# Slabs 2 to 7 of an encoder layer: rows loaded as 32 by 32 squares, normed and turned on VectorE

**Profiler page.** The page is one execution under the profiler, slowest core; times in us unless marked ns, Lnnn a source line. Parts: engine busy times, 40 slices in busy tenths (PEclk is TensorE's granted clock), DMA queues, the critical chain, the costliest instruction groups (busy, mean ns, idle before and its releaser), DMA issues.

```text
span 716.0 us, 12429 instructions; the slowest of 8 cores (712.5 to 716.0 us)
## 1 busy us (share of the span) xinstructions
PE 693.3 (97%) x5095; PEld 663.7 (93%) x5095; DVE 458.9 (64%) x938; ACT 275.6 (38%) x444; POOL 33.2 (5%) x61
## 2 busy tenths in 40 slices
PE   6999999999999999999999999999999999999993
PEld 3899999999999999999988888889899999999993
DVE  5798676757585874356768776776655555554445
ACT  3655152525242425225344334543643333333220
POOL 1010000000000000020210000000000000000003
PEclk9999999999999999999999999999999999999997
DMA  8862221221213101425888758845257555555401
GB/s 214 235 204 85 64 80 50 81 64 58 69 56 115 56 12 56 138 63 172 177 169 163 143 113 186 224 151 199 66 170 243 177 177 177 184 181 177 166 1 60
DMA packets 67576, 92.64 MB, mean 129 GB/s; under 512 B 34400, under 2 KB 57208, under 8 KB 61632
## 3 DMA queue, kind: packets, MB, share of 16 engines
q1 hardware_dynamic: 65248, 84.69, 41.3%
q10 hardware_dynamic: 2272, 7.16, 3.3%
HBM read 76.72 MB, written 13.15 MB: 126 GB/s over the span
## 4 chain that ended last, share of the span: by engine, by line
PE 88%; DVE 5%; ACT 3%; DMA 1%; issue 1%; POOL 0%; POOLq 0%; ACTq 0%; DVEq 0%
PE psum L868 23%; PE psum L869 23%; PE psum L870 23%; PE psum L1033 6%; PE psum L1014 2%; PE psum L828 2%; PE psum L949 2%; PE psum L1015 2%; PE psum L915 1%; PE psum L932 1%; DMA xb<-in_x_win 1%; PE psum L1155 1%; PE psum L838 1%; DMA w_raw<-in_w_ch 1%; PE psum L1071 1%
## 5 line engine op out<-in xcount | busy, mean ns | idle before, releaser
L2001 DVE TENSOR_TENSOR s_lo<-s_raw,s_hi 128x2048 fp32r<-128x2048 f32 x37 | 84.8, 2292 | 73.1 <-ACT s_hi L1509 72.9
L1509 ACT ACTIVATE s_hi<-s_raw 128x2048 fp32r<-128x2048 f32 x35 | 67.0, 1915 | 112.3 <-PE psum L870 112.3
L868 PE MATMUL psum<-h_hi,s_hi 128*128 128x264 f32 x352 | 100.8, 286 | 0.0
L869 PE MATMUL psum<-h_lo,s_hi 128*128 128x264 f32 x352 | 100.7, 286 | 0.0
L870 PE MATMUL psum<-h_hi,s_lo 128*128 128x264 f32 x352 | 100.4, 285 | 0.0
L868 PE MATMUL psum<-hT_hi,wx_hi 128*128 128x256 f32 (+1 forms) x320 | 94.0, 294 | 1.7 <-DVE hT_lo L1801 1.1
L870 PE MATMUL psum<-hT_hi,wx_lo 128*128 128x256 f32 (+1 forms) x320 | 91.8, 287 | 0.0
L869 PE MATMUL psum<-hT_lo,wx_hi 128*128 128x256 f32 (+1 forms) x320 | 91.8, 287 | 0.0
L868 PE MATMUL psum<-hT_hi,wk_hi 128*128 128x256 f32 (+2 forms) x248 | 74.3, 300 | 0.0
L869 PE MATMUL psum<-hT_lo,wk_hi 128*128 128x256 f32 (+2 forms) x248 | 72.5, 292 | 0.0
L870 PE MATMUL psum<-hT_hi,wk_lo 128*128 128x256 f32 (+2 forms) x248 | 72.5, 292 | 0.0
(11 more groups left out here) (295 smaller groups left out, 1537.6 us busy)
## 6 DMA issues: line engine op xcount, KB each, us to landing
s_raw<-in_w_stream SPq DMA_DIRECT2D x37, 1024.0 KB, 4.9
xb<-in_x_win ACTq DMA_DIRECT2D x13, 512.0 KB, 3.5
w_raw<-in_w_ch SPq DMA_DIRECT2D x10, 512.0 KB, 3.9
kB<-k_hi_ch SPq DMA_DIRECT2D x6, 592.0 KB
kA<-k_hi_ch SPq DMA_DIRECT2D x6, 592.0 KB, 6.8
kA<-k_lo_ch SPq DMA_DIRECT2D x6, 592.0 KB, 8.9
v_heads<-v_stage SPq DMA_DIRECT2D x16, 192.0 KB, 2.4
k_hi_ch<-kst_hi SPq DMA_DIRECT2D x8, 384.0 KB, 2.6
```

The lines of the kernel that those rows point to most:

```text
L868: pe.matmul(out, lhs[0], rhs[0], start=first, stop=False)
L869: pe.matmul(out, lhs[0], rhs[1], start=False, stop=False)
L1509: a.activation(s_hi[u % HR][:, :, :], s_raw[u % RR][:, :, :], ACT.Copy).then_inc(s_hi_done, 1)
L2001: v.tensor_tensor(s_lo[u % HR][:, :, :], s_raw[u % RR][:, :, :], raw_view(s_hi[u % HR][:, :, :]), ALU.subtract).then_inc(s_lo_done, 1)
```

**Timings so far.**

| what | before |
|---|---|
| time, median of 3 (us) | 719.49 (718.87 to 733.26) |
| profiled execution's own time (us) | 717.83 |
| its span on the slowest core; the other cores (us) | 716.0; 712.5 to 714.9 |
| busy in the span: PE, DVE, ACT, POOL | 693.3 (97%), 458.9 (64%), 275.6 (38%), 33.2 (5%) |
| 134 to 168 us, busy: PE, DVE, ACT | 34.00, 23.71, 10.68 |
| 168 to 202 us, busy: PE, DVE, ACT | 34.00, 22.91, 10.57 |
| chain that ended last | PE 88%, DVE 5%, ACT 3%, DMA 1%, issue 1% |
| main DMA queue, whole span | 65248 packets, 84.69 MB, 41.3% of 16 engines |

**Reference program.**

```python
h = (x - mean(x)) * rsqrt(var(x) + 1e-5) * ln_in_g + ln_in_b      # 2048 rows of 1024
proj = h @ w_in                                                  # u, q, k, v, f, z, xbc, dt
... conv over xbc, gates from f and dt, scan, attention over all keys, pooling
y = mixed @ w_out ; h = layer_norm(ALPHA * h + y) ; h = layer_norm(ALPHA * h + swiglu(h))
```

**Patch.** For slabs 2 to 7 the rows are loaded a second time, as squares: partition q*32+i holds, for rows i*8 to i*8+7, the columns of quarter q of each 128. Means and scales of the rows are computed from the row tiles as before, stored to a small DRAM tensor and loaded back in the layout of the squares. VectorE norms the squares, turns them with its 32 by 32 transpose into the place of `hT_lo`, and applies gain and shift as columns; ScalarE makes `hT_hi`, and VectorE `hT_lo` in place. TensorE's transposes of tiles 4 to 15 go away (that of the sample tile stays). The moments of tiles 4 and 5 are taken in slab 0, ahead of its gates; tiles 14 and 15, needed later as residual rows, are normed after the gates of slab 6. The cache keys are loaded to another place, and a few semaphores are merged.

```diff
+NORMED = SLABS * KT
+SQ = 32
+COL_HALVES = (range(0, KT // 2), range(KT // 2, KT))
+SQ_HALVES = (range(0, 4), range(4, 8))
+
+
+H_COUNT = {SAMPLE_T: BLOCK_TILES + 1, TILES - 3: BLOCK_TILES + 2, TILES - 2: BLOCK_TILES + 3}
...
+    row_stats = nc.dram_tensor("row_stats", [SLABS, TPS, P, 2], F32).ap()
...
-    ck = [put(f"cache_k{i}", "raw", i * FOX_W * 4, [P, FOX_W]) for i in range(2)]
+    ck = [put(f"cache_k{i}", "xr", 5 * 336 * 4 + i * FOX_W * 4, [P, FOX_W]) for i in range(2)]
+    hT_raw = put("hT_raw", "hT", KT * 576 * 4, [P, KT, 576])
+    xq = put("x_squares", "raw", 0, [P, SLAB // SQ, KT, SQ])
...
+        def squares_load(s):
+
+            x = t["x_win"][s * SLAB:(s + 1) * SLAB].rearrange("(i r) (k q j) -> q i r k j", i=SQ, q=P // SQ, j=SQ)
+            for q in range(P // SQ):
+                sp.dma_start(xq[q * SQ:(q + 1) * SQ, :, :, :], x[q]).then_inc(squares_in, 16)
+
+        def stats_round(s):
+
+            n = s - BLOCK_SLABS
+            sp.wait_ge(rstd_done, TPS * s + TPS)
+            sp.dma_start(row_stats[s].rearrange("t p c -> p t c"), rm[:, TPS * n:TPS * n + TPS, :]).then_inc(stat_out, 16)
+            sp.wait_ge(stat_out, 16 * (n + 1))
+            if n:
+                sp.wait_ge(turned, 2 * n)
+            for q in range(P // SQ):
+                sp.dma_start(mr[q * SQ:(q + 1) * SQ, :, :],
+                             row_stats[s].rearrange("t p c -> (t p) c").rearrange("(i r) c -> i r c", i=SQ)).then_inc(squares_in, 16)
...
+        squares_load(BLOCK_SLABS)
...
+            if 0 < s < OWN - 1:
+                stats_round(s + 2)
+                squares_load(s + 2)
             for kind, i in slab_groups(s):
                 g = GROUP[s, kind, i]
+                if (s, kind, i) == (0, "v", 1):
+                    stats_round(BLOCK_SLABS)
...
-                if (s, kind, i) == (5, "v", 10):
+                if (s, kind, i) == (OWN - 1, "v", 13):
+                    sp.wait_ge(turned, 2 * (SLABS - BLOCK_SLABS))
                     for u in range(2):
                         w_load(sp, PREFIX_UNITS + u)
...
+            own = moments_at(tile)
+            to = own[0:r, 1:2] if BLOCK_TILES <= tile < SAMPLE_T else rstd[0:r, k:k + 1]
+            g.tensor_tensor(to, own[0:r, 1:2], half[0:r, 0:1], ALU.pow).then_inc(rstd_done, 1)
...
-                pe.wait_ge(h_lo, slab_tiles(s)[-1] + 1 - BLOCK_TILES)
+                pe.wait_ge(block_lo, KT * (s + 1))
...
-                if 0 < s < OWN and pos == 3:
-                    transposes(TPS * (s + 1))
-                if 0 < s < OWN and pos == 6:
-                    transposes(TPS * (s + 1) + 1)
...
+        def cols_high(s, blocks):
+
+            if blocks[0] == 0:
+                act.wait_ge(full, GROUP[(s - 2,) + slab_groups(s - 2)[-1]] + 1)
+            act.wait_ge(scaled, KT * (s - BLOCK_SLABS) + blocks[-1] + 1)
+            a.activation(hT_hi[:, blocks[0]:blocks[-1] + 1, cols_of(s)], hT_raw[:, blocks[0]:blocks[-1] + 1, cols_of(s)],
+                         ACT.Copy).then_inc(block_hi, len(blocks))
...
+                if 0 < s < OWN and pos in (5, 6):
+                    cols_high(s + 1, COL_HALVES[pos - 5])
                 if 0 < s < OWN and pos == 3:
-                    h_high(TPS * (s + 1))
-                if 0 < s < OWN and pos == 6:
-                    h_high(TPS * (s + 1) + 1)
+                    for nt in (TPS * s + 7, TPS * s + 8):
+                        next_rows(nt)
...
+        def squares_normed(s, part):
+
+            n = s - BLOCK_SLABS + 1
+            if part == 0:
+                dve.wait_ge(squares_in, 16 * 2 * (P // SQ) * n)
+            for r in SQ_HALVES[part]:
+                ch.done(v.tensor_scalar(xq[:, r, :, :], xq[:, r, :, :], mr[:, r, 0:1], mr[:, r, 1:2], ALU.subtract, ALU.mult))
+
+        def squares_turned(s):
+
+            dve.wait_ge(full, GROUP[(s - 2,) + slab_groups(s - 2)[-1]] + 1)
+            ch.step(v.tensor_scalar(norm_cols[:, s, :, :], norm_cols[:, SLABS, :, :], real[:, s:s + 1], None, ALU.mult))
+            for part in SQ_HALVES:
+                r0, r1 = part[0], part[-1] + 1
+                v.transpose(hT_raw[:, :, cols_of(s)].rearrange("p k (i r) -> p r k i", i=SQ)[:, r0:r1, :, :], xq[:, r0:r1, :, :]).then_inc(turned, 1)
+
+        def cols_scaled(s):
+
+            dve.wait_ge(turned, 2 * (s - BLOCK_SLABS + 1))
+            for b in range(KT):
+                h = hT_raw[:, b, cols_of(s)]
+                v.tensor_scalar(h, h, norm_cols[:, s, 0, b:b + 1], norm_cols[:, s, 1, b:b + 1], ALU.mult, ALU.add).then_inc(scaled, 1)
+
+        def cols_low(s, blocks):
+
+            b0, b1, c = blocks[0], blocks[-1] + 1, cols_of(s)
+            dve.wait_ge(block_hi, KT * s + b1)
+            dve.wait_ge(scaled, KT * (s - BLOCK_SLABS) + b1)
+            v.tensor_tensor(hT_lo[:, b0:b1, c], hT_raw[:, b0:b1, c], raw_view(hT_hi[:, b0:b1, c]),
+                            ALU.subtract).then_inc(block_lo, len(blocks))
...
-            if 0 < s < OWN:
-                norm_a(TPS * (s + 1))
+            if 1 < s < OWN - 1:
+                norm_moments(TPS * (s + 2))
+                norm_moments(TPS * (s + 2) + 1)
+            if 1 < s < OWN:
+                squares_normed(s + 1, 0)
...
+                if s == 1 and pos == 2:
+                    norm_moments(TPS * (s + 2))
+                    norm_moments(TPS * (s + 2) + 1)
+                if 1 < s < OWN and pos == 2:
+                    squares_normed(s + 1, 1)
+                    squares_turned(s + 1)
...
-                if 0 < s < OWN and pos == 0:
-                    norm_b(TPS * (s + 1))
-                    norm_a(TPS * (s + 1) + 1)
...
-                if 0 < s < OWN and pos == 4:
-                    h_low(TPS * (s + 1))
...
+                if s == 1 and pos == 5:
+                    squares_normed(s + 1, 0)
+                    squares_normed(s + 1, 1)
+                    squares_turned(s + 1)
+                if 0 < s < OWN and pos == 5:
+                    cols_scaled(s + 1)
+                if 0 < s < OWN and pos in (6, 7):
+                    cols_low(s + 1, COL_HALVES[pos - 6])
+                if s == 0 and pos == 8:
+                    norm_moments(BLOCK_TILES)
+                    norm_moments(BLOCK_TILES + 1)
...
+                if s == OWN - 1 and pos == 9:
+                    for tile in (TILES - 3, TILES - 2):
+                        norm_gain(tile)
+                        norm_b(tile)
...
```

More of the change, by code:

```diff
@@ L299, in build @@
     h0 = (put("h0", "cv", 0, [P, KT, SLAB]), put("h1", "xwbt", 0, [P, 5, SLAB]))
-    norm_cols = put("norm_cols", "cv", KT * SLAB * 4, [P, BLOCK_SLABS, 2, KT])
+    norm_cols = put("norm_cols", "cv", KT * SLAB * 4, [P, SLABS + 1, 2, KT])
+    at = KT * SLAB * 4 + (SLABS + 1) * 2 * KT * 4
+    mr = put("means_and_scales", "cv", at, [P, SLAB // SQ, 2])
+    rm = put("row_moments", "cv", at + SLAB // SQ * 8, [P, SAMPLE_T - BLOCK_TILES, 2])
     norm_rows = put("norm_rows", "kst", 0, [2 * KT, P])
@@ L405, in build @@
     norm_rows_tr, norm_cols_done = sem("norm_rows_transposed"), sem("norm_columns_done")
-    norm_in, late_in, consts_in, conv_hist_in, pool_hist_in = (sem("norm_and_late_consts_in"), sem("scan_consts_in"), sem("consts_in"),
-                                                              sem("conv_history_in"), sem("pool_history_in"))
+    norm_in, late_in, consts_in, conv_hist_in = (sem("norm_and_late_consts_in"), sem("pool_history_and_scan_consts_in"), sem("consts_in"),
+                                                 sem("conv_history_in"))
+    squares_in, stat_out, turned, scaled = sem("x_squares_and_stats_in"), sem("row_stats_stored"), sem("x_squares_turned"), sem("cols_scaled")
     x_in = [sem(f"x_rows{i}_in") for i in range(3)]
@@ L477, in slab_cols, with cols_of @@
         return slice(SLAB - (HALO if wide else 0), SLAB + MIX)
+    def cols_of(s):
+        return slice((s % 2) * SLAB, (s % 2) * SLAB + SLAB)
     def weight(u):
@@ L515, in build, with moments_at @@
     HI = {g: n for n, g in enumerate(g for g in GROUPS if g[1] in ("k", "q", "ck"))}
+    def moments_at(tile):
+        return rm[:, tile - BLOCK_TILES, :] if BLOCK_TILES <= tile < SAMPLE_T else mv[:, tile % 3, :]
     def rows_bank(tile):
@@ L688, in _ @@
         sp.wait_ge(gates_done, SLABS)
-        sp.dma_start(t["out_logf"], lf[:, 14:16, :]).then_inc(logf_out, 16)
-        sp.dma_start(t["out_slogf"], lf[0:DEC, KB - 1, :]).then_inc(logf_out, 16)
+        sp.dma_start(t["out_logf"], lf[:, 14:16, :]).then_inc(y_out, 16)
+        sp.dma_start(t["out_slogf"], lf[0:DEC, KB - 1, :]).then_inc(y_out, 16)
         sp.wait_ge(full, len(GROUPS))
@@ L812, in _ @@
         x = xb[0:OWN8, 2, :]
-        pool.wait_ge(ln4_in, 32)
+        pool.wait_ge(lf_in, 48)
         pool.wait_ge(n4, 1)
@@ L824, in transposes @@
             r = rows(tile)
-            pe.wait_ge(h_done, tile + 1)
-            pe.wait_ge(*((h_lo, tile - BLOCK_TILES) if tile > BLOCK_TILES else (block_lo, BLOCKS)))
```

(68 more changed lines are left out.)

26 lines of the change are left out of this document (9 added, 17 removed).

**Forecast.** TensorE, full in slabs 1 to 6 and 88% of the chain of waits, was taken to bound the kernel. 719.5 - 10.4 for removed transposes + 2 given back = 711 us, range 706 to 723.

**Outcome.** Slower: a run takes 1.0% more time than it did.

| what | before | after |
|---|---|---|
| time, median (us) | 719.68 of 4 (718.87 to 733.26) | 729.73 of 4 (724.55 to 754.46) |
| ratio of undisturbed runs | | 1.0104 [1.0073, 1.0135]: slower, within 2% |
| profiled execution; its slowest core (us) | 717.83; 716.0 | 728.97; 727.1 |
| its other cores (us) | 712.5 to 714.9 | 712.2 to 725.1 |

A forecast was written before the change was run, and what follows sets the result against it.

The forecast's parts named there:

- TensorE bounds the slabs, and twelve sets of transposes go away at 0.87 us each: Slabs 1 to 6: TensorE's work sets a slab's length; two sets fewer per slab save 10.4 us, 36.2 to 34.5 us a slab.
- VectorE has 4 us more per slab and stays under TensorE: VectorE per slab: loses 7.7 us of passes, gains 6.5 and 5.1; about 23 us busy in 34 before, so TensorE still bounds.
- The squares take 14 us a load, from 28 ns a packet: Second load of rows, per slab: 8192 packets of 128 B at 28 ns over 16 engines take 14 us.
- The rival of 72 ns a packet and 758 us: Square loads at 72 ns a packet: load 37 us, five rounds lose 9.5 us each; slower by over 2%, chance 0.12.
- The statistics' trip, an estimated 7 us together with norming and turning: Added to the squares' 14 us load, these 7 us make a buffer round of 21 us, within the 34.5 us slab.
- I give 2 us back: Allowance of 2 us added for tight slab 1, slab 0's moments ahead of the gates and slab 7's late start.
- two smaller points: Slab 0's two moments ahead of the gates, for which ScalarE waits, and slab 7's late VectorE start; within the 2 us.
- Slab 7's late start: Slab 7 starts late on VectorE; its cost was counted within the 2 us given back.

**Why the prediction missed: slab 1 cost 5 to 13 us where 2 were given back in all.**

**The cause.** 711 us were forecast and 729.7 measured, 1.0104 [1.0073, 1.0135] of the time before. The main cause is slab 1. It took 36.8 us on every core before and 41.5 to 49.5 after, since slab 2's norming, turning and scaling are piled up in it and wait, at the head of VectorE, for row statistics that go through DRAM. With these replaced by constants slab 1 fell to 41.2 to 43.0 us on all cores and the kernel took 717.6 us. With the pile spread over the slab as well, slab 1 was 37.9 us and the one undisturbed execution took 715.9 us. Both stand against about 719 before: with slab 1 mended in this way the change brings some 3 us, by a single execution. The 711 us are not reached even so; slab 1 still was 1.1 us over before, where 1.7 under was counted.

**TensorE bounds the slabs, and twelve sets of transposes go away at 0.87 us each: right where slabs are steady.** Slabs 3 to 5 went from 36.2 to 34.5 us, and slabs 2 to 6 together gave 8.8 us, five of the six 1.74 us that were counted. The sixth lay in slab 1 and was more than lost there.

**VectorE has 4 us more per slab and stays under TensorE: right.** 29.6 us busy of 34.5, 3.7 more than before. Within it the 32 by 32 transpose of 128x1024 was mis-sized: 2.13 us alone and 1.99 in a pair, not 1.28. The sum came out by luck, as the sixteen passes of 128x256 kept VectorE busy for 5.4 us and not the 6.5 counted.

**The squares take 14 us a load, from 28 ns a packet: too long, and built of other parts.** A packet of this queue took 16.5 ns in a steady slab, but the four transfers hold SyncE for 5.2 to 10.7 us while they are issued, and each lands a median of 5.7 us after its issue; the load took 8.6 to 14.4 us, 10.5 in a steady slab of the slowest core. No steady slab waits for it. The rival of 72 ns a packet and 758 us fell with it.

**The statistics' trip, an estimated 7 us together with norming and turning: the step that failed.** In slabs 3 to 5 the store lands in 2.7 to 4.3 us, and nothing waits. The first one is issued at 58 to 60 us, beside two tile loads and stores of keys that the issue of the first squares had pushed back. On the slowest core it took 11.4 us to land, and the load another 9.0 until it was used: 20.4 us, before a norming and turning of 6.9 us, which alone fills the 7 us. By core the store took 6.8 to 13.0 us and the load 1.8 to 7.1. VectorE, which works in order, waited 0 to 8.3 us, and ScalarE behind it 12.3 us on that core, so that TensorE found no free PSUM bank for 4.8 us. The packets of the store are of 8 B and stand on the DMA engines between 4 KB packets of ScalarE's tile loads. The Trainium skill, in "DMA: Bandwidth & Descriptors", section "Issuing engines are not separate DMA queues", says that transfers started by different engines run on the same 16 DMA engines and interleave there; the trace agrees, with the 8 B packets at 9 ns between others of 160 ns and more. That is not all of it: the slowest core's DMA engines were 97% busy from 60 to 66 us and 6% from 66 to 70, with the store still open.

**"I give 2 us back" for the tight slab 1 and two smaller points: far too little, and the pile a part of it.** On the core that never waited for statistics, slab 1 still took 41.5 us, which is 4.7 over before and 6.4 over what it should have been without its two sets of transposes. A pile of 8.8 us put into the kernel before at the same place cost slab 1 2.2 to 3.7 us and the kernel 1.0035 [1.0021, 1.0049]. Spreading the pile in the changed kernel gave 3.6 us. What I priced was whether VectorE's busy time fits in the slab (33 us of 41.5 there, it does); what costs is that a bank is freed, and ScalarE's next copy made, behind a block of work that stands ahead of it in the engine's order. Two moments now stand ahead of slab 0's gates. TensorE waits 0.7 us for the gates' results (`dta_ones`) and 0.7 for `cv` right behind them on all eight cores, where it had no wait before, and slab 0 is 0.8 to 1.7 us longer from its first product, by core. That takes up most of the 2 us and leaves little for slab 1. Slab 7's late start shows no cost: from there to the first head the slowest core took 79.6 us, and the cores before 78.8 to 79.8.

**The clock was not in the sum.** On the slowest core TensorE's idle stretches of 4.8 and 2.9 us in slab 1 were each followed by 3.4 to 3.5 us at granted clock 0.50, the 1.2 GHz level. That is 3.8 us on the same 268 matmuls: 48.1 us = 35.05 work + 3.8 lower clock + 9.3 idle.

**Not foreseen and not settled: a head of attention.** In the profiled execution three cores, the slowest among them, lost 3 to 6 us in the fifth of the six heads, where the chain of the slowest shows 7.2 us of the next keys' DMA. Without the statistics' trip two cores still showed it (19.2 and 21.0 us, for 15.4 to 16.1 before), without it and with the pile spread none, with short tile loads none, with the squares in long runs four, with the squares behind the statistics three. In the kernel before with an added pile one core took 17.1 us, for at most 16.1 without it. No run took this part by itself. It is 5.8 us of the slowest core's 11.1, so it adds to the loss; but slab 1 makes a loss without it: the core whose slab 1 took 49.5 us lost only 1.8 us in the fourth head and 0.8 in the fifth, and ended at 725.1 us, 10.3 over its own time before, and the core whose slab 1 took 41.5 us lost nothing in a head and ended at 712.2, 2.7 under.

**What is shown and what is not.** Shown: the differing part of slab 1 is the wait for the statistics (gone with them). What else is on the DMA engines lengthens the trip: with the tile loads shortened to 16 rows, seven of eight cores no longer waited, the kernel took 716.5 us, the load's mean landing fell from 5.3 to 2.4 us and the store's from 10.6 to 7.7; with the squares issued behind it the store's fell to 7.5, and with the squares loaded in few large packets to 8.1. The squares did not stand in its way themselves, as they had landed before it was issued, on every core. With short tile loads the stores of keys were still open beside the statistics, with the squares behind them the full tile loads were, and each left the store at about 7.6 us, where 2.7 to 4.3 are to be had. Not shown: that both together bring it there, as no run took both away; and what holds it while the DMA engines are nearly idle, 3% busy from 62 to 68 us on a core whose store, with short tile loads, was open from 58.5 to 70.7.

**What to carry to other kernels.**

When work moves to another engine, look apart from its busy time at the first round of it: what it waits for there, what else is on the DMA engines just then, and what stands behind it in the order of its engine, above all whatever frees a buffer of the bottleneck. A store and load back through DRAM, small as it is, wants to be issued a good 20 us ahead of its use while large transfers are under way (20.4 us here on the slowest core), or at a quiet time. A gain that is the same in five stages can be lost in the one stage where the pipeline is filled.

**What the runs showed of the hardware.**

- A store of 2 KB to DRAM landed in 2.7 to 4.3 us in slabs 3 to 5 and in 6.8 to 13.0 us in slab 0, depending on the core, with the same instructions on all eight. In slab 0 it landed 0.2 to 2.1 us after the last transfer that was open when it was issued. The Trainium skill, in "DMA: Bandwidth & Descriptors", section "Latency and other measured facts", gives about 2 us as a transfer's fixed cost; slabs 3 to 5 come near it, slab 0 was three to six times that.
- Transfers of many small packets hold the engine that issues them: four of 2048 packets of 128 B each held SyncE for 5.2 to 10.7 us in slabs 2 to 5 and for 10.5 to 13.6 us the first time, and everything in its order behind them. The same bytes in four transfers of 32 packets of 8 KB held it for 1.8 to 4.4 us.
- VectorE's 32 by 32 transpose of 128x1024 fp32 into a strided tile took 2.13 us, where a subtraction of the same size took 1.23.
- TensorE's granted clock fell to 0.50 after it had idled for 5 us, not in the idle stretch: windows at 86 to 90 us show 1.00 with no matmul, 92 to 94 us show 0.50 with TensorE full.
